# A hybrid decoder layer on one core: order of the weight loads of the pair blocks, engines of the last norm, place of one attention mask

## The chip, the cores and the metric

The kernel runs on one core of a Trainium2 chip. The metric is the device time of one execution in microseconds (us), smaller is better. A core has five engines that run their own instruction queues side by side: PE (TensorE, matrix products and transposes), DVE (VectorE), ACT (ScalarE), POOL (GpSimd) and SP (SyncE, here only an issuer of DMAs). They wait for each other by semaphores. All data is float32. An fp32 matrix product shows as two PE instructions in the trace, a transpose as one.

## The reference

One layer over 1024 tokens of width 1024:

```
proj  = x @ w_in                       # split into four head groups
y_sb  = stick_breaking_attention       # 4 heads of 64
  z      = q k^T / 8                   # queries of one block of 128, all keys up to the block's end
  sp     = where(key < query, softplus(z), 0)
  log_w  = where(key < query, z - reversed_cumsum(sp), -inf)
  out    = exp(log_w) v
y_da  = differential attention         # 4 heads, softmax twice, with a position bias
y_sc  = short gated convolution
y_rw  = RWKV-7 time mixing             # a linear recurrence with a 64x64 state, 4 heads
x1    = LayerNorm(alpha x + concat(y) @ w_out)
ffn   = for each token its two best of 16 experts, weighted by gates
        expert: (silu(x w_g) * (x w_u)) @ w_down,  w_in 1024 x 512, w_down 256 x 1024
out   = LayerNorm(alpha x1 + ffn)
```

alpha is 2^(1/4).

## The kernel before

**The queues.** Each engine has one program. For the middle part (attention, RWKV, output projection, router) a planner in the kernel, `make_plan`, writes the order of each engine's steps ahead of time: every step has an engine, a cost in us and the steps it depends on, and the planner takes, greedily, the step that can start first, with ranks for ties and a rule that keeps RWKV ahead of the attention (`RW_SHARE`). The costs it uses are estimates in the code; changing one changes the order in which the queues are written.

**Stick-breaking attention** (`sb`, 8 query blocks x 4 heads = 32 items, two heads make a pair). The PE step `z` (`sb_scores`, L1549) computes the scores of both heads of a pair into two PSUM tiles. ACT step `a` (L785, L788, L790) computes ln(1+exp(-|z|)). DVE step `l1` adds max(z,0) (L1129) and zeroes the masked part of the last 128 columns with the matrix SL (L1130); `l2` is the reversed cumulative sum (L1133); `l3` subtracts it from z (L1135) and adds NEGD to the last 128 columns (L1136; NEGD is 0 below the diagonal and -1e30 on and above it). ACT step `e` takes exp (L846), PE transposes the weights (L1386), ACT copies them (L807), PE multiplies them with v (L1594). From query block 4 on, the scores of the next pair wait until `l3` of both heads of this pair is done, since they are written to the same PSUM. RWKV products (L1492) with their evacuations on DVE (L1084 to L1108) and ACT (L824) are planned between these.

**The experts.** Blocks 0 to 15 are one expert each with 128 places. Further tokens go to pair blocks (16 to 29): 64 places of one expert and 64 of another, so a pair block needs two weight loads: `loads_of(b)` is `[2b-16, 2b-15]`. Only as many pair blocks run as the routing fills; here 16 to 19 do, so there are 24 loads, 0 to 23. A load is 2 MiB for the first product (`load_up`) and 1 MiB for the second (`load_down`). There are `WS` = 5 places for weights: load n goes where load n-5 was, when the block that used it has done its first product (`up_done`) or its second (`down_done`). The PE order is: transpose of h of block b, turn of the gathered rows of block b+2, first product of b+1, second product of b. The result rows of a block (512 KiB) are written to DRAM by `store_y(b)`. All loads and stores are issued by SP, in order, each behind its own wait. For blocks 0 to 15 the order is load b+5, store b. For the pair blocks (L638 on) it is: the stores 11 and 12, then loads 16 and 17; the stores 13 and 14, then loads 18 and 19; store 15, then 20 and 21; store 16, then 22 and 23; store 17, and so on. The rows of x1 for a block are gathered by POOL (L693).

**The end.** When all rows are stored, for each of eight tiles of 128 tokens POOL gathers the two expert rows of each token (L710), ACT scales the first by its gate (L948), DVE adds the second (L1374), adds alpha x1 (L1375), takes mean and variance (L1171, L1174, L1175), ACT computes 1/sqrt (L830, L832), the shift (L834) and applies both (L837), DVE multiplies the gain (L1165), POOL adds the bias (L719), SP stores the tile (L655). `normalise` and `row_stats` are the same helpers that the first norm uses.

Of the kernel before, what the change touches and what calls it, by code (L numbers as in the profile page):

```python
# [107 lines left out]
def layer_kernel(nc, x, w_in, w_out, da_lambda, da_subln, sc_conv, rw_mu, rw_vecs, rw_w_up, rw_a_up, rw_g_up,  # L108
# [3 lines left out]
    with ctx:  # L112
# [51 lines left out]
        def Q(i):  # L164
# [16 lines left out]
            y_zero y_scaled fin_stat fin_norm fin_gain fin_ready out_st gb_in ids_ready vchain achain pchain""".split()  # L181
# [151 lines left out]
        def make_plan():  # L333
# [36 lines left out]
            for it in range(NI):  # L370
# [5 lines left out]
                if kind == "sb":  # L376
                    if it % 2 == 0:
                        back = 2 if i < 4 else 1
                        add("pe", ("z", it), n / 500 + 0.2, ("l3", it - 2 * back + 1) if it >= 2 * back else None)
                    add("act", ("a", it), 3 * sca(n) + 0.2, ("z", 2 * pair), ("l3", two_ago) if it >= 2 else None)  # L380
                    add("dve", ("l1", it), vec(n) + 0.5, ("a", it), freed)
                    add("dve", ("l2", it), vec(n) + 0.1, ("l1", it))
                    add("dve", ("l3", it), vec(n) + 0.4, ("l2", it))
                    add("act", ("e", it), sca(n), ("l3", it))
                    weights = ("e", it)
                else:
                    for m in range(2):
                        back = 2 if i < 4 and it - 2 >= NSB else 1
                        used = [("l3", NSB - 2), ("l3", NSB - 1)] if it - back < NSB else [("p", it - back, 0), ("p", it - back, 1)]
                        if m == 0:  # L390
                            add("pe", ("s", it), n / 500 + 0.2, *used)
# [135 lines left out]
        def _(sp):  # L527
# [108 lines left out]
            for load in range(WS, NE):  # L636
                load_up(load, load)
                load_down(load, load)  # L638
                store_y(load - WS)
            used = used_blocks(sp)  # L640
            for b in range(NE, BLOCKS):
                for done in {NE: [NE - 5, NE - 4], NE + 1: [NE - 3, NE - 2]}.get(b, [b - 3]):
                    with when_used(sp, used, done) if done >= NE else nullcontext():
                        store_y(done)
                with when_used(sp, used, b):
                    for load in loads_of(b):
                        e = sp.value_load(ids[0:1, load - NE:load - NE + 1], min_val=0, max_val=NE - 1)
                        load_up(load, e)
                        load_down(load, e)
            for b in range(BLOCKS - 3, BLOCKS):  # L650
                with when_used(sp, used, b):
                    store_y(b)
            for i in range(NT):
# [5 lines left out]
        def _(pool):  # L659
# [45 lines left out]

            def token_rows(i):
                if i >= 4:
                    pool.wait_ge(S["fin_stat"], i - 3)
                for s in range(2):
                    pool.indirect_dma_start(sum_bufs(i)[s], None, y_d[:, :],  # L710
                                            bass.IndirectOffsetOnAxis(ap=slots[:, s, i:i + 1], axis=0)).then_inc(yg_in[i % 4], 16)

            for i in range(4):
                token_rows(i)
            for i in range(NT):
                if i + 4 < NT:
                    token_rows(i + 4)
                pool.wait_ge(S["fin_gain"], i + 1)
                pool.tensor_tensor(x1[:, i, :], x1[:, i, :], gb[:, 3, :], ALU.add).then_inc(S["fin_ready"], 1)  # L719

        @block.scalar
        def _(act):
# [191 lines left out]
            def turned_h(b):  # L914
# [2 lines left out]
                    act.wait_ge(S["down_done"], b - 1)  # L917
                A(hTb[b % 2], bank[6][:, 0:FE].rearrange("p (k t) -> p k t", t=P), ACT.Copy).then_inc(S["h_tev"], 1)

            xg_copy(0)  # L920
            xg_copy(1)
            gate_exp(0)
            for b in range(NE):
                if b == NE - 2:
                    used = used_blocks(act)
                turned_h(b)
                with when_used(act, used, b + 2) if b + 2 >= NE else nullcontext():
                    xg_copy(b + 2)
                with when_used(act, used, b + 1) if b + 1 >= NE else nullcontext():
                    gate_exp(b + 1)  # L930
                down_half(b)
            for b in range(NE, BLOCKS):
                with when_used(act, used, b):
                    turned_h(b)
# [7 lines left out]
                    down_half(b)  # L942


            def scale_rows(i):
                act.wait_ge(yg_in[i % 4], 32 * (i // 4 + 1))
                ya, _ = sum_bufs(i)
                A(ya, ya, ACT.Copy, scale=gates[:, 0, i:i + 1]).then_inc(S["y_scaled"], 1)  # L948

            scale_rows(0)  # L950
            for i in range(NT):
                if i + 1 < NT:
                    scale_rows(i + 1)
                normalise(i, S["fin_stat"], S["fin_norm"])

        @block.vector
        def _(v):
# [163 lines left out]
            def stick(it, step):  # L1121

                _, i, hh = items[it]
                n, p, q0 = (i + 1) * P, it % 2, i * P
# [12 lines left out]

            def logits(it, m):

# [227 lines left out]
                    down_half(b)  # L1367


            for i in range(NT):  # L1370
                v.wait_ge(S["y_scaled"], i + 1)
                ya, yb2 = sum_bufs(i)
                s = x1[:, i, :]
                link(STT(ya, yb2, gates[:, 1, i:i + 1], ya, ALU.mult, ALU.add))  # L1374
                link(STT(s, s, ALPHA, ya, ALU.mult, ALU.add))  # L1375
                row_stats(i, S["fin_stat"])
                if i >= 1:
                    gain(i - 1, 1, S["fin_norm"], S["fin_gain"])
            gain(NT - 1, 1, S["fin_norm"], S["fin_gain"])

        @block.tensor
        def _(pe):
# [156 lines left out]
            def sb_scores(it):  # L1539
# [5 lines left out]
                for c in range(0, n, 512):  # L1545
                    e = min(n, c + 512)
                    for h in range(2):
                        hs = slice(HD * h, HD * h + HD)
                        last = MM(sb_score(it + h)[:, c:e], qk[hs, j, i * P:(i + 1) * P], qk[hs, 2 + j, c:e], start=True, stop=True)  # L1549
# [206 lines left out]
```

## Time and profile before

| | |
|---|---|
| median of three runs | 1256.6 us (1253.85 to 1259.67) |
| the profiled execution | 1258.11 us, of which the span from first to last instruction is 1256.1 us |
| busy share of the span | PE 85%, DVE 49%, ACT 30%, POOL 10% |
| mean granted PE clock | 0.927 |
| chain that ended last, shares | PE 66%, DVE 22%, DMA 5%, ACT 3%, issue 2% |

The span falls into stages: input projections until about 393 us; stick-breaking attention between RWKV products, 393 to 592; differential attention with the rest of RWKV, to 667; output projection, first norm and router, to 865; counting of tokens, to 915; the expert blocks 0 to 15, to about 1117, and the pair blocks, to 1178; the sum of the expert rows and the last norm, to 1256.

Busy time says how long an engine had an instruction in work. The chain of waits goes back from the last instruction to what released it, and so on; only time on that chain is time of the kernel. In a row of a timeline the first number is the start in us from the span's start, the second the duration in us, and what stands in brackets is how long the engine had been idle, and who released it.

### The profile page before, as it was taken

Reading aid. Unit: us, or ns where it says so; the run is one execution under the profiler, and the core shown is the slowest. Engines: PE = TensorE matmul, PEld = TensorE weight load, DVE = VectorE, ACT = ScalarE, POOL = GpSimd, SP = SyncE. Lnnn points to the kernel's source line nnn. Section 1 sums busy time; section 2 is a strip of 40 time slices with the busy share of each in tenths; the row PEclk is TensorE's granted clock in tenths of the full one; section 3 lists DMA queues with packets and bytes.
Section 4 is the critical chain, followed back from the end, with each engine's and each line's share of the span. In section 5 each row is a group of like instructions: output and inputs, shape, how many; then the busy total and the mean of one; then the engine's idle time right before and its main releaser. Section 6 shows DMA issues by size and latency. Waiting matters only on the chain.

```text
span 1256.1 us, 18555 instructions
## 1 busy us (share of the span) xinstructions
PE 1073.2 (85%) x7700; PEld 596.6 (47%) x7700; DVE 614.1 (49%) x1035; ACT 381.7 (30%) x728; POOL 119.9 (10%) x91
## 2 busy tenths in 40 slices
PE   7999999999998988888998999996289999976400
PEld 4444444444445777666774445564244444432100
DVE  2131493460004978688797678522622232222197
ACT  0000220210003665565465465532021221211042
POOL 0021000100001000010100001010010000000174
PEclk9999979999999999899998999997589999988755
DMA  7281101001100000000007100054449998699262
GB/s 240 83 312 47 34 17 35 16 0 34 50 1 2 3 2 3 2 3 2 3 3 287 65 17 18 34 218 150 181 163 368 346 357 325 243 372 370 98 232 110
DMA packets 54439, 152.21 MB, mean 121 GB/s; under 512 B 8108, under 2 KB 32973, under 8 KB 47693
## 3 DMA queue, kind: packets, MB, share of 16 engines
q1 hardware_dynamic: 49164, 132.05, 28.5%
q0 software_dynamic: 5184, 18.88, 4.1%
q8 instruction: 67, 1.10, 0.4%
q14 instruction: 24, 0.19, 0.0%
HBM read 123.91 MB, written 27.00 MB: 120 GB/s over the span
## 4 chain that ended last, share of the span: by engine, by line
PE 66%; DVE 22%; DMA 5%; ACT 3%; issue 2%; SPq 1%; POOL 0%; POOLq 0%; DVEq 0%; ACTq 0%
PE pb L1416 23%; PE pb L1685 10%; PE pb L1626 8%; PE pb L1492 6%; PE pb L1411 4%; PE pb L1386 3%; DVE arena L1133 3%; DVE mixT L1342 2%; PE pz L1565 2%; PE pz L1386 2%; DVE arena L1375 2%; DMA mid<-in_moe_w_in 2%; DVE arena L1129 1%; PE pz L1549 1%; PE pb L1594 1%
## 5 line engine op out<-in xcount | busy, mean ns | idle before, releaser
L1416 PE MATMUL pb<-arena 128*128 128x512 f32 x672 | 291.9, 596 | 1.8 <-DVE arena L978 1.8
L1416 PEld LDWEIGHTS pb<-arena 128*128 128x128 f32 x672 | 127.9, 191 | 162.7 <-issue 161.6
L1492 PE MATMUL pb<-arena 64*64 64x64 f32 x2944 | 111.5, 226 | 14.8 <-DVE arena L1090 5.5
L1626 PE MATMUL pb<-mid,mixT 128*128 128x512 f32 x256 | 120.5, 606 | 1.3 <-DMA mid<-in_w_out 1.3
L1492 PEld LDWEIGHTS pb<-arena 64*64 64x64 f32 x2944 | 99.3, 139 | 34.7 <-issue 10.4
L1340 DVE TENSOR_SCALAR mixT<-mixT 128x256 f32<-128x256 f32 x20 | 5.9, 294 | 195.2 <-ACT mixT L906 195.2
L1685 PE MATMUL pb<-mid,mixT 128*128 128x512 f32 (+1 forms) x160 | 67.4, 636 | 13.4 <-DMA mid<-in_moe_w_in 6.7
L740 ACT ACTIVATE mid<-pb 128x512 f32<-128x512 f32 x26 | 15.5, 597 | 185.2 <-PE pb L1416 185.2
L1386 PE MATMUL pb<-cst,arena 128*128 128x128 f32 x352 | 60.5, 288 | 9.6 <-POOL arena L686 6.7
L1626 PEld LDWEIGHTS pb<-mid,mixT 128*128 128x128 f32 x256 | 46.2, 194 | 46.4 <-issue 45.7
L807 ACT ACTIVATE arena<-pb 128x512 f32<-128x512 f32 (+3 forms) x96 | 46.4, 483 | 55.2 <-PE pb L1386 55.0
L1386 PEld LDWEIGHTS pb<-cst,arena 128*128 128x128 f32 x352 | 40.5, 143 | 32.3 <-issue 15.8
L1411 PE MATMUL pb<-arena 128*128 128x512 f32 x128 | 55.3, 592 | 0.0
L798 ACT ACTIVATE arena<-pz,stat 128x128 f32<-128x128 f32 (+7 forms) x64 | 47.0, 739 | 21.6 <-DVE stat L1148 21.3
L906 ACT ACTIVATE mixT<-pb 128x256 f32<-128x256 f32 x20 | 7.7, 383 | 141.4 <-PE pb L1685 141.4
L1148 DVE TENSOR_REDUCE stat<-pz 128x1 f32<-128x128 f32 (+7 forms) x64 | 48.5, 758 | 2.2
L1685 PEld LDWEIGHTS pb<-mid,mixT 128*128 128x128 f32 (+1 forms) x160 | 25.4, 179 | 44.4 <-issue 44.4
L1133 DVE TENSOR_TENSOR_SCAN arena<-cst,arena 128x128 f32<-128x128 f32 (+7 forms) x32 | 44.2, 1380 | 0.2
L679 POOL TENSOR_TENSOR arena<-arena,cst 128x256 f32<-128x256 f32 x8 | 7.7, 965 | 375.4 <-DVE arena L1086 375.4
L1162 DVE MEMSET mid<- 128x128 f32 x1 | 0.2, 165 | 88.6 <-PE pb L1416 88.6
L1565 PE MATMUL pz<-qk 32*128 32x512 f32 (+3 forms) x192 | 40.2, 529 | 2.5 <-DVE arena L1136 1.2
L1685 PE MATMUL pb<-vt,mixT 128*128 128x512 f32 (+1 forms) x80 | 39.0, 646 | 3.1 <-DMA arena<-in_moe_w_in 3.1
(242 smaller groups left out, 1596.6 us busy)
## 6 DMA issues: line engine op xcount, KB each, us to landing
mid<-in_moe_w_in SPq DMA_DIRECT2D x10, 2048.0 KB, 12.6
arena<-in_w_in SPq DMA_DIRECT2D x21, 512.0 KB, 3.9
vt<-in_moe_w_in SPq DMA_DIRECT2D x5, 2048.0 KB, 12.2
arena<-in_moe_w_in SPq DMA_DIRECT2D x5, 2048.0 KB, 12.3
mid<-in_moe_w_down SPq DMA_DIRECT2D x10, 1024.0 KB, 9.6
y_d<-mixT SPq DMA_DIRECT2D x20, 512.0 KB, 6.5
arena<-in_moe_w_down SPq DMA_DIRECT2D x9, 1024.0 KB, 7.1
qk<-in_moe_w_in SPq DMA_DIRECT2D x8, 1024.0 KB, 12.3
```

The source lines that it names most:

```text
L798: A((bufS, bufE)[m][p][:, 0:n], da_logits(it, m), ACT.Exp, bias=stat[:, 16 + 4 * p + m:17 + 4 * p + m], accum_out=stat[:, 18 + 4 * p + m:1 ...
L807: A(bufT[p][:, k0:k1, :], bank[4][:, 0:(k1 - k0) * P].rearrange("p (k t) -> p k t", t=P), ACT.Copy).then_inc(S["at_wT"], 1)
L1133: link(V.tensor_tensor_scan(bufE[p][:, rev], cst[:, ONES, 0:1].to_broadcast([P, n]), bufS[p][:, rev], 0.0, ALU.mult, ALU.add))
L1148: V.tensor_reduce(stat[:, 16 + 4 * p + m:17 + 4 * p + m], z, AX.X, ALU.max, negate=True).then_inc(S["da_max"], 1)
L1342: V.reciprocal(e, e).then_inc(S["gate_step"], 1)
L1386: return nc.tensor.transpose(o, i, C(IDENT))
L1411: last = MM(o, xT[:, k, t * P:(t + 1) * P], wv[:, k, :], start=k == 0, stop=k == KD - 1)
L1416: last = MM(o, wring[:, t % 4, k, :], xT[:, k, half * 512:(half + 1) * 512], start=k == 0, stop=k == KD - 1)
L1492: mm = MM(o[hs, q, :], lhs, rhs, start=first, stop=final)
L1565: last = MM(da_logits(it, m)[:, c:e], qk[lo:lo + 32, 4 + j, i * P:(i + 1) * P], qk[lo:lo + 32, 6 + j, c:e], start=True, stop=True)
L1626: last = MM(bank[6 + c], mixT[:, k, i * P:(i + 1) * P], wout[k][:, c * 512:(c + 1) * 512], start=n == 0, stop=n == 7)
L1685: last = MM(bank[4 + b % 2][rows, :], xgT[b % 2][:, k, rows], up_rows(load, k), start=k == 0, stop=k == KD - 1)
```

## The change

Three edits.

1. SP's order in the pair blocks. Each load stands in the queue right behind the previous one, and the store of block b stands behind the load that takes the place of block b's (last) load.
2. The end. ACT multiplies x1 by alpha during blocks 2 to 9, one tile of 128 rows a block. POOL only gathers. For each tile DVE does two operations, x1 += gate * row; ACT takes the mean (a copy that sums), the negative mean, the sum of squares, and 1/sqrt; DVE applies norm, gain and bias in two operations. For the last tile DVE takes mean and variance with the helper of before, before it finishes tile 6.
3. The mask of the stick-breaking attention. PE adds NEGD to the last 128 columns of the scores by a product with the identity, accumulated in PSUM; the two DVE operations on those columns go. The planner's costs change with it: `z` + 0.5, `l1` - 0.4, `l3` - 0.35 us.

```diff
-                        add("pe", ("z", it), n / 500 + 0.2, ...)
+                        add("pe", ("z", it), n / 500 + 0.7, ...)
-                    add("dve", ("l1", it), vec(n) + 0.5, ("a", it), freed)
+                    add("dve", ("l1", it), vec(n) + 0.1, ("a", it), freed)
-                    add("dve", ("l3", it), vec(n) + 0.4, ("l2", it))
+                    add("dve", ("l3", it), vec(n) + 0.05, ("l2", it))
...
+            stored = NE - WS
             for b in range(NE, BLOCKS):
-                for done in {NE: [NE - 5, NE - 4], NE + 1: [NE - 3, NE - 2]}.get(b, [b - 3]):
-                    with when_used(sp, used, done) if done >= NE else nullcontext():
-                        store_y(done)
-                with when_used(sp, used, b):
-                    for load in loads_of(b):
+                for load in loads_of(b):
+                    with when_used(sp, used, b):
                         e = sp.value_load(...)
                         load_up(load, e)
                         load_down(load, e)
-            for b in range(BLOCKS - 3, BLOCKS):
+                    if block_of(load - WS) == stored:
+                        with when_used(sp, used, stored) if stored >= NE else nullcontext():
+                            store_y(stored)
+                        stored += 1
+            for b in range(stored, BLOCKS):
...
             def token_rows(i):
                 if i >= 4:
-                    pool.wait_ge(S["fin_stat"], i - 3)
+                    pool.wait_ge(S["fin_sum"], i - 3)
...
-            for i in range(4):
+            for i in range(NT):
                 token_rows(i)
-            for i in range(NT):
-                if i + 4 < NT:
-                    token_rows(i + 4)
-                pool.wait_ge(S["fin_gain"], i + 1)
-                pool.tensor_tensor(x1[:, i, :], x1[:, i, :], gb[:, 3, :], ALU.add).then_inc(S["fin_ready"], 1)
...
+            def scale_x1(i):
+                act.wait_ge(S["x1_st"], 16 * NT)
+                A(x1[:, i, :], x1[:, i, :], ACT.Copy, scale=ALPHA).then_inc(S["x1_scaled"], 1)
...
                 down_half(b)
+                if 2 <= b < 2 + NT:
+                    scale_x1(b - 2)
...
+                if i < NT - 1:
+                    act.wait_ge(S["fin_sum"], i + 1)
+                    step_on(A(junk, x1[:, i, :], ACT.Copy, accum_out=mean))
+                    step_on(A(minus, mean, ACT.Copy, scale=-1.0 / D))
+                    step_on(A(junk, x1[:, i, :], ACT.Square, bias=minus, accum_out=var))
+                    step_on(A(rstd, var, ACT.Ln, bias=small[:, 34:35], scale=1.0 / D))
+                else:
+                    act.wait_ge(S["fin_stat"], 1)
+                    step_on(A(rstd, var, ACT.Ln, bias=small[:, 34:35]))
+                A(rstd, rstd, ACT.Exp, scale=-0.5).then_inc(S["fin_norm"], 1)
...
-                    link(TT(bufS[p][:, q0:n], bufS[p][:, q0:n], C(SL), ALU.mult))
...
-                    link(TT(bufS[p][:, 0:n], sb_score(it), bufE[p][:, 0:n], ALU.subtract))
-                    TT(bufS[p][:, q0:n], bufS[p][:, q0:n], C(NEGD), ALU.add).then_inc(S["sb_log"], 1)
+                    TT(bufS[p][:, 0:n], sb_score(it), bufE[p][:, 0:n], ALU.subtract).then_inc(S["sb_log"], 1)
...
+            def add_rows(i):
+                v.wait_ge(yg_in[i % 4], 32 * (i // 4 + 1))
+                s = x1[:, i, :]
+                for n, y in enumerate(sum_bufs(i)):
+                    last = STT(s, y, gates[:, n, i:i + 1], s, ALU.mult, ALU.add)
...
+            def finish(i):
+                mean, var, minus, rstd = fin_stat(i)
+                v.wait_ge(S["fin_norm"], i + 1)
+                link(STT(x1[:, i, :], x1[:, i, :], minus, gb[:, 2, :], ALU.add, ALU.mult))
+                STT(x1[:, i, :], x1[:, i, :], rstd, gb[:, 3, :], ALU.mult, ALU.add).then_inc(S["fin_ready"], 1)
+            v.wait_ge(S["x1_scaled"], NT)
             for i in range(NT):
+                add_rows(i)
+                if i == NT - 1:
+                    v.wait_ge(S["fin_sum"], NT)
+                    row_stats(i, S["fin_stat"])
                 if i >= 1:
+                    finish(i - 1)
+            finish(NT - 1)
...
-                        last = MM(sb_score(it + h)[:, c:e], ..., start=True, stop=True)
-                        if e == n:
-                            last.then_inc(S["sb_z"], 1)
+                        MM(sb_score(it + h)[:, c:e], ..., start=True, stop=e < n)
+                for h in range(2):
+                    MM(sb_score(it + h)[:, n - P:n], C(IDENT), C(NEGD), start=False, stop=True).then_inc(S["sb_z"], 1)
```

## Rows read from the trace of the kernel before

**Rows 1.** The stage of stick-breaking attention: us, busy us of PE, PEld, DVE, ACT, POOL; clock, DMA, GB/s

```profile
393.00:592.00 199.00, 168.56 (x3522) 136.62 (x3520) 165.01 (x292) 116.55 (x205) 15.81 (x18) 0.97 0.01 3
```

**Rows 2.** Groups of instructions, 393 to 592 us: busy us, mean ns | idle before

```profile
L1130 DVE TENSOR_TENSOR arena<-arena,cst 128x128 f32<-128x128 f32 x32 | 10.2, 317 | 1.1
L1136 DVE TENSOR_TENSOR arena<-arena,cst 128x128 f32<-128x128 f32 x32 | 9.9, 310 | 1.1
L1594 PE MATMUL pb<-arena,vt 128*64 128x128 f32 x256 | 17.8, 284 | 2.8 <-ACT arena L807 2.8
```

**Rows 3.** Chain of waits, 393 to 592 us: start, us, what

```profile
402.61 0.30 DVE arena L1130
...
549.41 2.04 PE pz L1549 x8
```

**Rows 4.** Who waited for whom, 393 to 592 us: us, times, longest

```profile
PE pz L1549 <- DVE arena L1136: 4.6, 4, 1.9
```

**Rows 5.** SP's DMA issues in order of time

```profile
1069.63 12.09 SPq L613 DMA_DIRECT2D y_d<-mixT  x2
1082.62 0.36 SPq L604 DMA_DIRECT2D arena<-in_moe_w_in  x1
...
1106.11 0.34 SPq L604 DMA_DIRECT2D mid<-in_moe_w_in  x1
...
1117.04 0.33 SPq L613 DMA_DIRECT2D y_d<-mixT  x1
...
1136.60 0.33 SPq L609 DMA_DIRECT2D arena<-in_moe_w_down  x1
```

**Rows 6.** Short windows of the same stretch: us, PE clock, DMA share, GB/s

```profile
1056.00:1068.00 12.00, 1.00 0.65 231
1068.00:1080.00 12.00, 1.00 0.23 87
...
1140.00:1150.00 10.00, 0.83 1.01 404
```

**Rows 7.** Chain of waits, 1094 us to the end

```profile
1093.87 6.87 PE pb L1685 x16
...
1108.57 15.46 DMA qk<-in_moe_w_in
...
1132.99 3.45 PE pz L1708 x16
...
1141.11 19.13 DMA mid<-in_moe_w_in
1160.47 9.40 PE pb L1685 x32
```

**Rows 8.** Timeline of the end: start, us, engine, line

```profile
1191.94 1.15 ACT L948 ACTIVATE mixT<-mixT,gates 128x1024 f32<-128x1024 f32 x1 [13.30 <-DMA mixT<-y_d,slots]
...
1194.44 1.22 DVE L1375 SCALAR_TENSOR_TENSOR arena<-arena,mixT 128x1024 f32<-128x1024 f32 x1
...
1197.33 1.27 DVE L1374 SCALAR_TENSOR_TENSOR mixT<-mixT,gates 128x1024 f32<-128x1024 f32 x1
1197.45 0.29 ACT L830 ACTIVATE stat<-stat,small 128x1 f32<-128x1 f32 x1 [0.98 <-DVE stat L1175]
1197.68 1.74 POOL L710 DMA_INDIRECT mixT<-y_d,slots  x1 [2.48 <-DVE stat L1175]
...
1202.84 3.31 POOL L719 TENSOR_TENSOR arena<-arena,qk 128x1024 f32<-128x1024 f32 x1 [2.16 <-DVE arena L1165]
...
1203.98 3.25 DVE L1375 SCALAR_TENSOR_TENSOR arena<-arena,mixT 128x1024 f32<-128x1024 f32 x1
...
1207.27 1.29 DVE L1171 BATCH_NORM_STATS2 stat<-arena 128x6 f32<-128x512 f32 x2
...
1250.51 2.34 POOL L719 TENSOR_TENSOR arena<-arena,qk 128x1024 f32<-128x1024 f32 x1 [1.16 <-DVE arena L1165]
```

**Rows 9.** ACT line L798: duration ns min/median/max, first and last start

```profile
L798 ACT ACTIVATION_READ_ACCUMULATOR arena<-pz,stat x64: 191/201/233, 593.5 to 799.8; 128x1 f32 x64
```

More of the change, by code:

```diff
@@ L180, in layer_kernel @@
             slot_hot slot_sum up_done exp_g gate_step gated h_t h_tev down_done y_ev xg_t xg_tev
-            y_zero y_scaled fin_stat fin_norm fin_gain fin_ready out_st gb_in ids_ready vchain achain pchain""".split()
+            y_zero x1_scaled fin_sum fin_stat fin_norm fin_ready out_st gb_in ids_ready vchain achain pchain""".split()
         S = {n: sem(n) for n in names}
@@ L378, in make_plan @@
                         back = 2 if i < 4 else 1
-                        add("pe", ("z", it), n / 500 + 0.2, ("l3", it - 2 * back + 1) if it >= 2 * back else None)
+                        add("pe", ("z", it), n / 500 + 0.7, ("l3", it - 2 * back + 1) if it >= 2 * back else None)
                     add("act", ("a", it), 3 * sca(n) + 0.2, ("z", 2 * pair), ("l3", two_ago) if it >= 2 else None)
-                    add("dve", ("l1", it), vec(n) + 0.5, ("a", it), freed)
+                    add("dve", ("l1", it), vec(n) + 0.1, ("a", it), freed)
                     add("dve", ("l2", it), vec(n) + 0.1, ("l1", it))
-                    add("dve", ("l3", it), vec(n) + 0.4, ("l2", it))
+                    add("dve", ("l3", it), vec(n) + 0.05, ("l2", it))
                     add("act", ("e", it), sca(n), ("l3", it))
@@ L942, in _, with step_on @@
                     down_half(b)
[L945 to L950, printed above, removed]
-            for i in range(NT):
-                if i + 1 < NT:
-                    scale_rows(i + 1)
-                normalise(i, S["fin_stat"], S["fin_norm"])
+            def step_on(ins):
+                ins.then_inc(S["achain"], 1)
+                links[0] += 1
+                act.wait_ge(S["achain"], links[0])
+            for i in range(NT):
+                mean, var, minus, rstd = fin_stat(i)
+                junk = pz[i % 2][:, :]
+                if i >= 4:
+                    act.wait_ge(S["fin_ready"], i - 3)
+                if i < NT - 1:
[8 more added lines that the diff above has]
+                A(rstd, rstd, ACT.Exp, scale=-0.5).then_inc(S["fin_norm"], 1)
         @block.vector
@@ L1123, in stick @@
                 _, i, hh = items[it]
-                n, p, q0 = (i + 1) * P, it % 2, i * P
+                n, p = (i + 1) * P, it % 2
                 if step == "l1":
@@ L1367, in _ @@
                     down_half(b)
-            for i in range(NT):
[L1371 to L1376, printed above, removed]
+            def add_rows(i):
[3 more added lines that the diff above has]
+                    last = STT(s, y, gates[:, n, i:i + 1], s, ALU.mult, ALU.add)
+                    if n == 0:
+                        link(last)
+                last.then_inc(S["fin_sum"], 1)
+            def finish(i):
+                mean, var, minus, rstd = fin_stat(i)
+                v.wait_ge(S["fin_norm"], i + 1)
+                link(STT(x1[:, i, :], x1[:, i, :], minus, gb[:, 2, :], ALU.add, ALU.mult))
+                STT(x1[:, i, :], x1[:, i, :], rstd, gb[:, 3, :], ALU.mult, ALU.add).then_inc(S["fin_ready"], 1)
+            v.wait_ge(S["x1_scaled"], NT)
+            for i in range(NT):
+                add_rows(i)
+                if i == NT - 1:
+                    v.wait_ge(S["fin_sum"], NT)
+                    row_stats(i, S["fin_stat"])
                 if i >= 1:
-                    gain(i - 1, 1, S["fin_norm"], S["fin_gain"])
-            gain(NT - 1, 1, S["fin_norm"], S["fin_gain"])
+                    finish(i - 1)
+            finish(NT - 1)
         @block.tensor
@@ L1548, in sb_scores @@
                         hs = slice(HD * h, HD * h + HD)
-                        last = MM(sb_score(it + h)[:, c:e], qk[hs, j, i * P:(i + 1) * P], qk[hs, 2 + j, c:e], start=True, stop=True)
-                        if e == n:
-                            last.then_inc(S["sb_z"], 1)
+                        MM(sb_score(it + h)[:, c:e], qk[hs, j, i * P:(i + 1) * P], qk[hs, 2 + j, c:e], start=True, stop=e < n)
+                for h in range(2):
+                    MM(sb_score(it + h)[:, n - P:n], C(IDENT), C(NEGD), start=False, stop=True).then_inc(S["sb_z"], 1)
             def da_scores(it):
```

## The prediction, written before the change was run

> **What bounds the kernel now.** I read the page's shares of the chain first, then the kernel stage by stage (busy time of the engines in windows), then for each edit the view that shows its own place: groups and chain for the attention, SP's issues and the DMA share for the pair blocks, the timeline for the end.
>
> Between 393 and 592 us two engines are nearly full: PE works 168.6 of 199 us and DVE 165.0 [rows 1]. Neither is the bound alone; the chain goes back and forth between the RWKV products on PE and the attention's operations on DVE. In the pair blocks PE waits for weights: its last wait there, before the first product of block 19, follows 19.13 us of a load of 2 MiB that was issued at 1141.11 [rows 7]. That load did not take 19 us by itself. The DMA engines move 404 GB/s at a share of 1.01 in the middle of it [rows 6], so it stood behind others, and it is the bytes that are late. But shortly before, from 1056 to 1080, the share was 0.65 and 0.23 [rows 6]: the transfers had nothing to do, because SP stood before store 12 (issued 11.76 us after store 11, a 12.09 us piece with its issue) with loads 16 and 17 behind it until 1082.62 [rows 5]. In the end PE does nothing and DVE works without a pause in a period of 7.36 us a tile, where one operation, L1375, takes 3.25 us though the same operation on the same shape took 1.22 at the first tile [rows 8].
>
> **The pair blocks.** The clock of this part is the block: 11.76 us, a store each [rows 5]. With the new order load 16 goes out when block 11 has given its place free, behind store 10, about 1059 instead of 1082.62, then one load per block. The idle DMA time of [rows 6] is 0.35 x 12 + 0.77 x 12 = 13.4 us, and some 2 to 3 us more before load 18 went out at 1106.11 [rows 5] (an estimate from the waits around it). What of it comes back is set by when places fall free, so I replay the queue. Store 15 keeps its time, 1117.0 [rows 5]; loads 16 to 19 have landed, load 20's first part too; its second part and load 21's first follow at 1116.2 and 1118.3. They, store 15 and the gather of a block are 4.2 MB, 10.4 us at 404 GB/s, and have landed by 1129. Block 17 then starts at once, at about 1117.6 (before, its product waited for a load until 1124.03, 1108.57 + 15.46 [rows 7], 6.5 us), and block 16 ends 11.8 us after block 15, at about 1128.3: a first product is 6.87 us, a second 3.45 [rows 7], the turns the rest. Then SP issues load 21's second part, store 16 and the first and second part of load 22, and the first of load 23, all by 1132. That is 6.5 MiB or 6.8 MB, 16.9 us: 1145.2. Before, the same five started at 1136.60 [rows 5] and load 23 ended at 1160.24 [rows 7], 23.6 us later; of the 6.7 us more, 2.7 were transfers still queued, and the last 4 are what load 23's second part and the landing add. So the first product of block 19 starts near 1149.2 instead of 1160.47: **11 us** less. The work behind it is unchanged: 9.40 us for the product in place of 6.87 [rows 7], since PE has waited before it in both.
>
> For the bounds: if all 16 us of idle DMA time came back it would be 16; if block 17 or 18 waited for weights still, each us of it is lost, and a wait as long as block 17's of before (6.5) leaves some 4. The stores move behind loads. Store 16 is then behind one transfer of 1 MiB, 2.6 us; the copy of results that needs its buffer comes 20 us later. What is queued behind the loads' own waits on SP are only stores, and they are needed by POOL at the very end alone. Neither costs.
>
> **The multiplication by alpha on ACT** is 8 operations of 1.15 us [rows 8], one in each of blocks 2 to 9. It stands before ACT's copy of the turned h, which PE needs some 7 us later (the first product lies between), and ACT is busy about 3 of the 11.76 us: nothing. Were there no cover, it would be 9 us.
>
> **The end.** DVE before, per tile: 1.28 + 3.25 + 1.29 + 0.21 + 0.15 + 1.22 us, with gaps 7.36. The 3.25 (1203.98 to 1207.23) stand beside POOL's addition (1202.84 to 1206.15), and after its end the operation has just its 1.1 us to go [rows 8]: it waited for POOL. With no POOL arithmetic left I take 1.28 for every DVE operation with a gate or a statistic as its scalar. After: four of them, 5.12, with 0.04 gaps 5.28 us a tile. ACT per tile: a copy 1.15, its accumulator read 0.20 [rows 9], a small copy 0.29, the square 1.2 and 0.20, then 0.29 and 0.20, with gaps 3.7 us. It is under DVE's period, so DVE stays the bound, except once at the start. From the landing of tile 0's rows (zero here): tile 0 summed at 2.65, tile 1 (lands 3.4, as before) at 6.05, tile 0's statistics at 6.45, its two operations until 9.1. The sum of tile i then starts at 9.15 + 5.28 (i - 2), that of tile 7 ends at 38.2, its statistics on DVE take 1.75 (L1171 is 1.29 of it [rows 8]), tile 6 is finished at 42.6, tile 7 at 45.2. The last store and what follows it took 3.25 us after POOL's last operation (1252.85 to 1256.1 [rows 8]). Sum 48.5. Before, from 1191.94 to 1256.1: 64.2. **15.7 us** less. The waits that DVE gives up go to nobody: next late would be ACT at 3.7, then the gathers at 2.5 us of POOL each tile.
>
> The bounds: 17.5 if the statistics of the first tile hid too; 7.5 if the gathers are late (a rival, below). The trace shows POOL's gather taking 1.74 us instead of 0.93 when it runs beside L1374 [rows 8], so DVE's operations hold it up somewhat, while L1374 itself stays at 1.27. The Trainium skill (SBUF — State Buffer, section "SBUF: two separate sides") says that DVE operations with two SBUF inputs and POOL operations that read SBUF take one port pair in turn, the loser blocked for the whole instruction. By that rule, the trace agrees for L1375 against L719 (1.22 against 3.25), and the edit removes every such pair.
>
> **The attention.** DVE loses 32 operations of 0.317 and 32 of 0.310 us, with their gaps 22.3 us in all [rows 2]. PE gains 32 products of 128 x 128, two instructions each. The nearest row is L1594: its 256 instructions come in pairs for two heads, 284 ns each with overlap, and a group of 28 of them takes 1.75 us in the timeline, 0.125 us a pair; the new ones follow each other, so 64 x 0.125 = 8 us (by its busy time of 17.8 us for 256 it would be 4.5 [rows 2]). On the chain between 393 and 592 lie 22 pieces of L1130 with 7.0 us and 21 of L1136 with 3.4 us [rows 3]: 10.4 us. On it lie also 15 pieces of scores (L1549), and each is now 0.5 us longer, 7.5. That gives 3. The other way: PE's 168.6 become 176.6, and its idle 30.4 us, a good third of it waits for DVE operations, shrink by what DVE is relieved of, 22.3 in 165 or 14% of the traffic, and more since waits grow steeply in a full queue; a third off gives 10 - 8 = 2 us. I take **3 us**. Both ends: all of the removed DVE time on the chain and the products beside other waits, 15 less; no DVE time gained and every product on the chain, 8 more. The planner writes other orders with its new costs; its costs of before were further from the rows (0.5 for the second mask operation and gap, 0.35 measured), so I see no bias, and 8 us to either side as its scatter is my choice, from the longest single waits of the stage, 1 to 2 us each [rows 4], a handful of them. What is gained here passes on: what follows, to 865, is PE work nearly without gaps.
>
> **The sum.** 1258.1 - 11 - 15.7 - 3 = 1228.4 us for the profiled execution. It stands 1.5 us above the median of the three runs (1256.6), so 1227.
>
> **Rivals.**
> *The gathers starve* (chance 0.11). DVE now runs two-input operations back to back with gaps of 0.04 us. If POOL could write the descriptors of the gathers of tiles 4 to 7 only when DVE stops, DVE would stop once, before tile 4, for the issue and landing of its rows, about 2.5 + 5.2 us, and the others would follow at 2.5 a tile. For: 1.74 beside L1374. Against: it did get through then, within one operation [rows 8]. The end gives 8 instead of 15.7: 1235. The Trainium skill (SBUF — State Buffer, the same section) describes such a starvation of DMAs from POOL's queue, under operations of DVE that use both ports.
> *The weights come no earlier* (0.10). The bytes are the same and the DMA engines run full; if transfers of loads 21 to 23 are held by places (their issue waits for blocks 16 and 17) more than I reckon, or blocks 17 and 18 wait, 4 us remain of 11: 1234.
> *The attention gives nothing or loses* (0.10): PE is the fuller engine and gets 8 us more: 1227 + 3 + 8 = 1238. *It gives more* (0.10): 15 less, 1215.
> *Slower than before* (0.03): the new order puts the scores with their masks ahead of RWKV products that could have run. PE works its queue in order, and the scores of a pair wait until `l3` of the pair before is done. In the four such matmul waits of before it stood 4.6 us, 1.9 at most [rows 4]. If it stood the whole run of an item's DVE steps at each of 16 pairs, 3.4 us on average and 54 in all, the attention would cost more than the 27 us that the two other edits give: 1256.6 - 27 + 54 = 1284. From 1.7 us a pair it decides. Against: the planner has the pair's dependence in its list.
> *The forecast* (0.56), own range 1219 to 1235.
>
> Neither a worse attention nor one other miss alone brings it above 1240; the range 1211 to 1241 leaves out the slower case, two misses together and part of the gains. A difference of 0.5% (6.3 us) is about what can be told from none. Faster by more: 0.95; within: 0.03; slower: 0.02, which is the last rival, less what of it stays within.
>
> **What would show it.** Pair blocks: SP's load 16 near 1059 and no window below a share of 0.8 from 1044 to 1104, both less the attention's gain; the last load's landing to the start of block 19's product 11 us earlier against store 10. End: no DVE operation over 1.4 us, period 5.3 us, first landing to end 48 to 49 us. Attention: 393 to the start of the differential attention about 196 us. Wrong would be: a DVE wait for gathered rows after tile 3; a wait of PE for weights before block 17 or 18; PE waits for L1135 longer than those for L1136 before.

## The result, and the profile after

The changed kernel takes 1219.22 us (median of 4 runs, 1213.13 to 1221.84), the kernel before 1255.26 us beside it (median of 4). The ratio is 0.9718 (95% interval 0.9686 to 0.9751), so it is 2.8% faster. Forecast were 1227 us and a range of 1211 to 1241. The profiled execution took 1221.84 us with a span of 1219.9; that of before had 1256.1, so 36.2 us of span are to be placed. All medians, ratios and intervals go by the fast executions alone; a few took two to three times as long and are left out.

Three marks split it: store 10, the last before the two orders of SP part, the issue of store 19, the last of the experts, and the first use of the gathered rows.

| stretch | before | after | difference |
|---|---|---|---|
| start to store 10 | 1057.87 | 1049.05 | -8.8 |
| store 10 to store 19 | 120.9 | 110.7 | -10.2 |
| store 19 to the first gathered rows | 13.2 | 13.9 | +0.7 |
| first gathered rows to the end | 64.2 | 46.3 | -17.9 |

SP's issues after, in order of time (the answer to [rows 5]); the first store is number 10:

```profile
1049.05 0.33 SPq L613 DMA_DIRECT2D y_d<-mixT  x1
1051.47 0.35 SPq L604 DMA_DIRECT2D arena<-in_moe_w_in  x1
...
1108.23 0.33 SPq L613 DMA_DIRECT2D y_d<-mixT  x1
1109.40 0.33 SPq L604 DMA_DIRECT2D arena<-in_moe_w_in  x1
...
1119.38 0.33 SPq L609 DMA_DIRECT2D arena<-in_moe_w_down  x1
1119.97 0.33 SPq L613 DMA_DIRECT2D y_d<-mixT  x1
1121.48 0.34 SPq L604 DMA_DIRECT2D mid<-in_moe_w_in  x1
...
1124.03 0.33 SPq L604 DMA_DIRECT2D mid<-in_moe_w_in  x1
```

Load 16 goes out 2.4 us behind store 10, where before 24.75 us lay between them; the last first-product load, 23, goes out at 1124.03, 75.0 us behind store 10 (83.2 before). The DMA share in windows of the same stretch (us, PE clock, share, GB/s):

```profile
1047.00:1059.00 12.00, 1.00 0.96 357
1059.00:1071.00 12.00, 1.00 0.96 354
1071.00:1083.00 12.00, 1.00 0.95 357
...
1107.00:1112.00 5.00, 1.00 0.82 250
...
1117.00:1121.00 4.00, 1.00 0.61 197
...
1131.00:1141.00 10.00, 0.74 1.01 424
1141.00:1151.00 10.00, 0.75 0.09 35
```

The hole of 0.65 and 0.23 is gone [rows 6]; small ones are left at 1107 and 1117, and then the DMA engines are full again until 1141. Store 16 goes out at 1119.97, right behind load 21: in the pair blocks a store stands behind the load that takes the place of the block's first load, not of its last. The chain of waits shows what that costs PE (the answer to [rows 7]):

```profile
1124.03 17.23 DMA mid<-in_moe_w_in
1141.51 9.31 PE pb L1711 x32
```

and the list of waits from 1085 us on (us, times, longest) has the whole of it:

```profile
PE pb L1711 <- DMA mid<-in_moe_w_in: 7.6, 1, 7.6
...
DVE arena L1386 <- DMA mixT<-y_d,slots: 15.1, 2, 13.9
...
PE pb L1711 <- DMA arena<-in_moe_w_in: 2.1, 1, 2.1
```

So PE still waits 7.6 us before block 19 and 2.1 us before block 18. The DVE waits for gathered rows are two, the 13.9 us before tile 0 and 1.2 before tile 1; none came later.

One period of the end, timeline (the answer to [rows 8]):

```profile
1185.03 1.03 ACT L961 ACTIVATE pz<-arena 128x1024 f32<-128x1024 f32 x1 [1.81 <-DVE arena L1386]
1185.27 1.74 POOL L712 DMA_INDIRECT mixT<-y_d,slots  x1 [1.97 <-DVE arena L1386]
...
1187.43 2.60 DVE L1386 SCALAR_TENSOR_TENSOR arena<-mixT,gates,arena 128x1024 f32<-128x1024 f32 x2
...
1188.04 0.20 ACT L968 ACTIVATE stat<-stat 128x1 f32<-128x1 f32 x1
1189.95 1.28 DVE L1394 SCALAR_TENSOR_TENSOR arena<-arena,stat,qk 128x1024 f32<-128x1024 f32 x1
...
1191.26 1.28 DVE L1395 SCALAR_TENSOR_TENSOR arena<-arena,stat,qk 128x1024 f32<-128x1024 f32 x1
...
1192.46 2.60 DVE L1386 SCALAR_TENSOR_TENSOR arena<-mixT,gates,arena 128x1024 f32<-128x1024 f32 x2
```

The two sums start at 1187.43 and again at 1192.46: 5.03 us a tile instead of 7.36. No single DVE operation is longer than 1.29 (2.60 is the time of two). ACT is through after 3.2 us (1185.03 to 1188.24) and waits 1.8.

The attention: busy us of PE, weight loads, DVE, ACT and POOL in 393 to 592 us, after (the answer to [rows 1]), and the group of the mask products:

```profile
393.00:592.00 199.00, 177.62 (x3640) 144.79 (x3636) 143.08 (x232) 116.47 (x204) 14.49 (x18) 0.97 0.01 3
```

```profile
L1577 PE MATMUL pz<-cst 128*128 128x128 f32 x64 | 11.4, 300 | 0.0
```

PE does 9 us more in the same time, DVE 22 us less. PE is now the fuller engine by far. The window does not hold the same work in both kernels: with the new order the differential attention starts at 608.17 instead of 591.86, and RWKV is further on.

### The profile page after: what moved, and what is told of

Its sections match the earlier page's. It is cut to its first block, busy times and chain, and to the rows that moved or that the text cites. A ratio compares the mean times of both kernels' runs of the same rounds, so it can differ in the third digit from the quotient of the medians.

```text
span 1219.9 us, 18618 instructions
## 1 busy us (share of the span) xinstructions
PE 1080.0 (89%) x7764; PEld 605.1 (50%) x7764; DVE 580.5 (48%) x951; ACT 386.4 (32%) x747; POOL 93.4 (8%) x83
## 3 DMA queue, kind: packets, MB, share of 16 engines
q1 hardware_dynamic: 49164, 132.05, 29.7%
## 4 chain that ended last, share of the span: by engine, by line
PE 75%; DVE 17%; DMA 4%; ACT 2%; issue 2%; SPq 1%; POOL 0%; POOLq 0%; DVEq 0%; ACTq 0%
PE pb L1442 24%; PE pb L1711 11%; PE pb L1652 9%; PE pb L1518 8%; PE pb L1437 5%; PE pb L1412 4%; PE pz L1591 2%; DVE mixT L1354 2%; PE pb L1620 2%; PE pz L1412 2%; DVE arena L1146 2%; PE pz L1671 2%; DVE arena L1386 1%; DMA mid<-in_moe_w_in 1%; PE pz L1575 1%
## 5 line engine op out<-in xcount | busy, mean ns | idle before, releaser
L737 ACT ACTIVATE mid<-pb 128x512 f32<-128x512 f32 x26 | 15.5, 598 | 186.5 <-PE pb L1442 186.5
L1160 DVE TENSOR_REDUCE stat<-pz 128x1 f32<-128x128 f32 (+7 forms) x64 | 48.5, 758 | 2.2
L737 ACT ACTIVATE qk<-pb 128x512 f32<-128x512 f32 x16 | 9.6, 597 | 103.7 <-PE pb L1442 103.7
L1620 PE MATMUL pb<-arena,vt 128*64 128x128 f32 x576 | 40.8, 289 | 0.0
## 6 DMA issues: line engine op xcount, KB each, us to landing
arena<-in_moe_w_in SPq DMA_DIRECT2D x5, 2048.0 KB, 13.2
qk<-in_moe_w_in SPq DMA_DIRECT2D x8, 1024.0 KB, 11.3
```

Source lines behind the costliest of these rows:

```text
L1160: V.tensor_reduce(stat[:, 16 + 4 * p + m:17 + 4 * p + m], z, AX.X, ALU.max, negate=True).then_inc(S["da_max"], 1)
L1620: last = MM(bank[5][HD * h:HD * h + HD, (q % 2) * P:(q % 2 + 1) * P], vt[:, k, v0 + h * HD:v0 + (h + 1) * HD], bufT[h][:, k, :], start=k = ...
```

## The experiments

Ratios are to the kernel before on the same chip, with 95% intervals in brackets, and "us less" is worked out from the ratio. "Store 10" is its time in the profiled execution: all that the attention edit can change lies before it. In the kernel before and the three experiments that run the same program up to the experts it stands at 1057.87, 1056.50, 1054.64 and 1058.82, so one profile tells it to some 4 us. Most of that scatter lies ahead of the attention: the last product of the input projections ends between 387.1 and 390.8 us in these four. The sharper mark in the traces is the stretch from that end to the first product of the experts:

| kernel | stretch, us | less than before |
|---|---|---|
| before, and the three with the same program there | 524.6 to 525.4 | |
| the new order without the mask product | 523.2 | 1.8 |
| the mask product in the old order | 515.5 | 9.5 |
| the mask product in the new order (edit 3 alone, the changed kernel twice, both split kernels) | 515.2 to 515.9 | 9.5 |
| the product twice, two traces | 519.8, 521.4 | 5.2, 3.6 |
| no mask at all | 505.5 | 19.5 |

**Edit 3 alone** (`e_mask`).

> Edit 3 alone (mask product on PE, two DVE operations less, the planner's new costs), pair blocks and end as before. The changed kernel reached the experts 8.8 us earlier than before. Theory A: this is the attention edit alone, 7 to 11 us under before (about 1246 to 1249). Rival: part of it is scatter of the run that was profiled; then it is 0 to 5 us.

Measured: 1244.82 us, ratio 0.9930 (0.9905 to 0.9954), 8.8 us less. Store 10 at 1046.25, and 9.8 us less in the stretch. The attention edit gives about 9 us by itself; I had put 3.

**The mask product in the old order** (`e_mask_oldorder`): edit 3 without the three changed planner costs.

```diff
                     for h in range(2):
+                        MM(sb_score(it + h)[:, c:e], ..., start=True, stop=e < n)
+                for h in range(2):
+                    MM(sb_score(it + h)[:, n - P:n], C(IDENT), C(NEGD), start=False, stop=True).then_inc(S["sb_z"], 1)
# and the DVE operations of SL and NEGD removed; make_plan as before
```

> The mask product and the two DVE operations less, but the planner keeps its old costs, so every queue has the order of before. Theory A (relief of DVE gives it, the order is neutral): as much as edit 3 whole, 7 to 11 us under before. Theory B (the new order gives it): 0 to 3 us under before, since PE gets 8 us more work.

Measured: 1244.80 us, 0.9928 (0.9903 to 0.9953), 9.0 us less, store 10 at 1046.58. Theory A: all of it is there without any new order, in the times and in the stretch.

**The new order without the mask product** (`e_order_only`): the three costs alone.

> The operations of before in the order that the new costs give. Theory A: within 3 us of before. Theory B: 5 us or more under before. If it is slower, the order fits only the lighter DVE.

Measured: 1252.20 us, 0.9984 (0.9968 to 0.9999), 2.0 us less, store 10 at 1053.58. The order alone is worth about 2 us (by the interval 0.1 to 4, by the stretch 1.8) and nothing that can be seen beside the product. Theory B falls.

**No mask at all** (`e_no_mask`): the kernel before with the two DVE operations taken out and no product added, so that it leaves out the mask. It still runs four pair blocks, 20 stores in all.

> The kernel before without any mask in the stick-breaking attention: the two DVE operations are left out and no product takes their place, so later keys are not masked; costs and orders of before. With the mask product it was 9 us under before. Theory A: the relief of DVE is worth 14 to 18 us and the product costs 5 to 8 of them, so this stands 14 to 18 us under before (about 1238 to 1241). Rival (the product costs nothing, as PE waits there anyway): 8 to 11 us under before.

Measured: 1238.08 us, 0.9862 (0.9834 to 0.9890), 17.3 us less (14 to 21 by the interval); store 10 at 1036.30. So 22.3 us of DVE work taken out bring 17 us by the times and 19.5 by the stretch, and the product takes back 17.3 - 9.0 = 8.3 of them by the times (10.3 by store 10, 10.0 by the stretch). Theory A, at the upper end or above it for both. The busy times in 393 to 592 us, first without a mask:

```profile
393.00:592.00 199.00, 178.95 (x3828) 146.76 (x3824) 156.02 (x269) 123.41 (x228) 15.71 (x18) 0.97 0.01 3
```

then with the product in the old order:

```profile
393.00:592.00 199.00, 179.62 (x3691) 146.67 (x3691) 151.74 (x250) 119.75 (x213) 15.68 (x18) 0.98 0.01 3
```

Both stand at 179 to 180 us of PE in 199, where it was 168.6 before. The relieved DVE lets PE be busy 10 us more; in the first kernel these are RWKV products and scores of later items (3828 instructions instead of 3522; from 575.8 us on the differential attention is in the window), in the second part of them are masks. What PE waited for in 393 to 592 us (us, times, longest), first in the kernel before:

```profile
PE pb L1492 <- DVE arena L1090: 4.7, 7, 1.4
PE pb L1492 <- DVE mid L1108: 4.5, 4, 1.9
PE pb L1492 <- DVE arena L1095: 3.2, 4, 1.1
```

then without a mask (two lines of code less stand before the RWKV products, so L1490 is the same line):

```profile
PE pb L1490 <- DVE mid L1108: 5.1, 6, 2.0
PE pb L1490 <- DVE arena L1090: 3.2, 5, 1.4
PE pb L1490 <- DVE arena L1095: 1.7, 3, 0.8
```

With the smaller groups, the waits of RWKV products for their evacuations on DVE fall from 18.5 to 12.1 us, and those of scores for `l3` from 5.8 to 2.3. L1108 has no part in it.

**The product twice** (`e_mask_twice`, `e_mask_twice_b`: one kernel, measured twice; the second time on the same chip as the changed kernel).

```diff
                 for h in range(2):
+                    MM(sb_score(it + h)[:, n - P:n], C(IDENT), C(NEGD), start=False, stop=False)
                     MM(sb_score(it + h)[:, n - P:n], C(IDENT), C(NEGD), start=False, stop=True).then_inc(S["sb_z"], 1)
```

> The changed kernel with each mask product done twice (NEGD added twice; the weights stay zero, so the output is the same). It measures the product's price: 32 more products, 8 us of PE at 0.125 us an instruction. Theory A (the stage is bound by PE by now): 6 to 9 us over the changed kernel. Rival (PE's waits absorb them): 0 to 3 us.

> The doubled mask product again, now beside the changed kernel on one chip. The first time it stood at 0.9762 of before, the changed kernel at 0.9718 in another call. Theory A (price of a product is its PE time): 5 to 8 us over the changed kernel. Rival (absorbed by waits): under 3 us.

Measured: 1223.59 us, 0.9762 (0.9733 to 0.9791), and 1224.53 us, 0.9758 (0.9738 to 0.9778), beside 1220.25 us, 0.9721 (0.9701 to 0.9741) of the changed kernel (`after_same`). 4.3 to 5.5 us more for 8 us of PE work; store 10 at 1054.52 and 1051.77, against 1049.05 and 1046.85. The times alone leave the absorption open, since the intervals overlap (0.9738 against 0.9741). The stretch does not: it is 4.3 and 5.9 us longer than the changed kernel's, where five traces with one product agree within 0.7. So more than half of the 8 us of these products is on the path. That adding the first product costs 10.0 us of stretch and the second about 5 is beyond that scatter; why the two differ stays open.

> The changed kernel once more, beside the three others of this call, so that they are compared on one chip: 1217 to 1221 where before stands at 1255, a ratio of 0.970 to 0.974.

**Edit 1 alone** (`e_pair`).

> Edit 1 alone (loads of the pair blocks as their places fall free). Theory A (late bytes): 10 to 11 us under before, block 19's first product 10 to 11 us closer to store 10, with PE's one wait for weights left there. Rival (the bytes come no earlier): 4 us.

Measured: 1244.28 us, 0.9920 (0.9895 to 0.9946), 10.0 us less. Store 10 to store 19 takes 108.1 us instead of 120.9. Its chain of waits in the pair blocks:

```profile
1123.22 3.46 PE pz L1710 x16
1131.23 15.67 DMA mid<-in_moe_w_in
1147.14 8.54 PE pb L1687 x32
```

Block 19 starts 90.6 us behind store 10 instead of 102.6, still right behind a transfer: the bytes come earlier, and PE with them.

**The loads split** (`e_split_loads`; `e_split_nest` has POOL's nested waits too).

```diff
-                    with when_used(sp, used, b):
-                        ...
-                        load_up(load, e)
-                        load_down(load, e)
...
+            for c in range(NE - WS, BLOCKS + 1):
+                for load in loads_from(c):               # whose place block c has used
+                    with when_used(sp, used, block_of(load)):
+                        load_up(load, id_of(load))
+                if c == NE - WS:
+                    continue
+                for load in loads_from(c - 1):
+                    with when_used(sp, used, block_of(load)):
+                        load_down(load, id_of(load))
+                with when_used(sp, used, c - 1) if c - 1 >= NE else nullcontext():
+                    store_y(c - 1)
```

```diff
-            for b in range(NE - 2, BLOCKS):
-                with when_used(pool, used, b) if b >= NE else nullcontext():
+            with ExitStack() as nest:
+                for b in range(NE - 2, BLOCKS):
+                    if b >= NE:
+                        nest.enter_context(when_used(pool, used, b))
                     pool.wait_ge(y_st[b % 2], 16 * (b // 2 + 1))
```

> The changed kernel with the loads of the pair blocks split: the first-product part of a load goes out when the place is free after the first product (load 22 before load 20's second part, load 23 before load 21's second part), and POOL's waits for the stores nested, so that unused pair blocks cost one branch and not ten. Theory A (block 19's product waits 7.6 us for bytes that stood behind second parts and places): that wait goes, 8 us less, and the gathers start some 2 us earlier: 9 to 11 us under the changed kernel. Rival (bandwidth alone bounds the pair blocks): 0 to 3 us.

> The changed kernel with the split loads of the pair blocks alone, POOL's waits as in the changed kernel. In the run with both, store 10 to store 19 took 98.9 us against 110.7, and store 19 to the first gather 5.4 against 7.4. Theory A: the split gives 9 to 12 us under the changed kernel and the nested waits the other 2. Rival: they share the gain evenly.

Measured: with both 1205.64 us, 0.9623 (0.9595 to 0.9651); the split alone 1207.44 us, 0.9631 (0.9607 to 0.9655), against 0.9721 of the changed kernel on the same chip, 11.3 us less. SP's issues with both:

```profile
1101.11 0.34 SPq L604 DMA_DIRECT2D arena<-in_moe_w_in  x1
1102.30 0.33 SPq L604 DMA_DIRECT2D mid<-in_moe_w_in  x1
1104.73 0.33 SPq L609 DMA_DIRECT2D qk<-in_moe_w_down  x1
...
1113.04 0.33 SPq L604 DMA_DIRECT2D mid<-in_moe_w_in  x1
1116.48 0.34 SPq L609 DMA_DIRECT2D arena<-in_moe_w_down  x1
```

and the chain behind them:

```profile
1117.77 7.04 PE pb L1716 x32
1125.58 1.76 DVE mixT L1359
1128.30 0.50 PE pb L1417 x2
1129.02 7.10 PE pb L1716 x32
```

The first parts of loads 21 and 22 go out at 1101.11 and 1102.30, before load 20's second part, and load 23's at 1113.04. No transfer stands in the chain, block 19's product follows block 18's in 11.25 us, and it takes 7.10 us instead of 9.31: PE no longer comes out of a wait, and the granted clock is 1.00 there, where the changed kernel has 0.74 and 0.75 in the windows before and around the product. 7.10 / 0.75 is 9.5, so the clock accounts for it. The 0.75 is a mean: in the changed kernel the clock stands at 0.5 (1.2 GHz) until about 1146 and at 1.00 (2.4 GHz) from there. So the rival that bandwidth alone bounds the pair blocks falls: the bytes fit, their order was wrong. POOL's nested waits show in the trace (store 19 to the first gather 5.35 us instead of 7.4, and 7.3 with the split alone), but the two kernels' intervals overlap: their 2 us are seen in the profile and not proven by the times.

**Edit 2 alone** (`e_end`).

> Edit 2 alone (sums and norm split over DVE and ACT, no arithmetic on POOL, alpha on ACT during blocks 2 to 9). Theory A: 17 to 18 us under before, period 5.0 us a tile. If the multiplications by alpha on ACT are not covered, up to 9 us less gain and a block period over 11.76 us in blocks 2 to 9.

Measured: 1237.66 us, 0.9876 (0.9847 to 0.9905), 15.5 us less by the ratio; from the first gathered rows to the end 45.9 us in its trace. The alpha copies on ACT cost nothing: they run between 960.27 and 1043.7 us, once a block, and store 0 to store 10 takes 117.68 us there and 117.66 before (store 10 to store 19, behind the copies, 120.97 and 120.89).

**The old end with the bias on DVE** (`e_end_bias_dve`).

```diff
-                pool.wait_ge(S["fin_gain"], i + 1)
-                pool.tensor_tensor(x1[:, i, :], x1[:, i, :], gb[:, 3, :], ALU.add).then_inc(S["fin_ready"], 1)
...
+            def gain_bias(i):
+                v.wait_ge(S["fin_norm"], i + 1)
+                link(TT(x1[:, i, :], x1[:, i, :], gb[:, 2, :], ALU.mult))
+                TT(x1[:, i, :], x1[:, i, :], gb[:, 3, :], ALU.add).then_inc(S["fin_ready"], 1)
```

> The end of before, but the bias of the last norm is added by DVE instead of POOL: one operation of 1.22 us more on DVE a tile, and no POOL arithmetic beside it. Theory A (POOL's addition holds DVE up): L1375 falls from 3.25 to 1.22, period 7.36 - 2.03 + 1.24 = 6.6 us, and the last addition is 1.2 instead of 2.3 us: 5 to 7 us under before. Rival (DVE's 3.25 has another cause, the gathers for example): period 8.6 us, 8 us over before.

Measured: 1248.75 us, 0.9963 (0.9940 to 0.9986), 4.6 us less; in its trace 57.1 us from the first gathered rows to the end, 7.1 less than before. One period of its timeline:

```profile
1210.13 1.68 POOL L710 DMA_INDIRECT mixT<-y_d,slots  x1 [3.67 <-DVE stat L1173]
1211.03 1.22 DVE L1371 TENSOR_TENSOR arena<-arena,qk 128x1024 f32<-128x1024 f32 x1
...
1212.17 1.28 DVE L1377 SCALAR_TENSOR_TENSOR mixT<-mixT,gates 128x1024 f32<-128x1024 f32 x1
1213.48 1.23 DVE L1378 SCALAR_TENSOR_TENSOR arena<-arena,mixT 128x1024 f32<-128x1024 f32 x1
```

The operation of 3.25 us takes 1.23, and it takes 1.22 at 1200.29 too, where a gather of POOL runs beside it; the period is 6.60. DVE does one operation more a tile and is faster: POOL's addition was what held it, not the gathers.

## Why the prediction was right, and where it was not

**The end.** Right in cause and kind. The period was reckoned at 5.28 us and is 5.03: DVE's operations last 1.28 as taken, but one that does not depend on the one before starts 1.20 us behind it (1191.26 and 1192.46), and only those that wait for their predecessor start 1.31 apart. I had put a gap behind each. Of the 2.2 us by which 46.3 lies under 48.5, the five periods from tile 2 to tile 7 are 1.2; the sum of tile 2 starts 0.3 earlier (8.82 instead of 9.15), as ACT is done before DVE has summed tile 1; from the sum of tile 7 to DVE's last operation it takes 0.3 less, and what follows that operation 0.3 less (2.96 instead of 3.25). By the times of the edit alone the gain is 15.5, with an interval that holds both 15.7 and 17.9 less the 0.7 before it. The experiment with the bias on DVE shows the step on which the sum stood: 2 us a tile were POOL's. That is shown by one change; what each of the other moves in edit 2 gives by itself was not measured. The Trainium skill (SBUF — State Buffer, section "SBUF: two separate sides") says that of a DVE operation with two SBUF inputs and a POOL operation that reads SBUF the later one is fully blocked; the trace agrees, 3.25 against 1.23 us.

**The starving gathers.** The rival fell. Of each pair of gathers for tiles 5 to 7 the first took 1.74 us beside DVE, the second about 1.02; from tile 2 on all rows had landed in time, and DVE's operations delayed a gather by one operation and no more.

**The pair blocks.** Forecast 11 us, measured 10.0 by the times of the edit alone and 10.2 to 12.8 in the traces. Most of the replay of the queue held: load 16 right behind store 10, store 16 11.74 us behind store 15, the first of the five transfers 70.3 us behind store 10 (reckoned 70.4). From there to the product of block 19 it takes 22.1 us, where I had 20.9. That load 21 would be there for block 18 was wrong by 2.1 us, and a wait of PE before block 18 was one of the signs that I had named for being wrong; I had it landing at 1129, just when it was needed, without a margin. What I did not ask is whether SP's new order was the right one. The same list of places shows that load 22's first part could have gone out some 16 us earlier (56.2 us behind store 10 in the split kernel, 72.4 in the changed one); that was another 11 us.

**The alpha copies** are hidden, as reckoned.

**The attention** is where the prediction went wrong: 3 us forecast, 9 measured. The direction of both terms was right. The price of the product, 7.5 us in the sum, lies between what the two comparisons give, 8.3 to 10.0 and 4.3 to 5.9. The failed term is the relief of DVE: "22 pieces of L1130 with 7.0 us and 21 of L1136 with 3.4 us" on the chain, 10.4 us, taken as all that the removed operations could give. They gave 17.3 by the times and 19.5 in the traces, of 22.3 us of work. The chain names one releaser at each step. In a stage where DVE serves two users, the attention's items and RWKV's evacuations, an operation of one that is not on the chain can still push back an evacuation that is: with the mask gone, PE waited 6.4 us less for RWKV's evacuations, which the edit does not touch, and 3.5 us less for the scores' `l3`. These two are 9.9 us; for the rest of the 17 to 19 us the traces were not taken apart. My other way, a third off PE's idle time, came out as such, from 30.4 to 20.1 us without a mask in 393 to 592, and still gave too little: idle time there is not all that the DVE work cost. The sign that I named, 196 us from 393 to the start of the differential attention, did not come: it is 198.9 us before, 191.7 with the product in the old order, and 215.2 in the changed kernel, since the new order puts RWKV's products first. It was no measure of the gain. The wait on which the slower rival stood is gone: in the changed kernel PE waits for no `l3` in that window, where it waited 4.6 us before. The planner's order, to which I gave 8 us either way, is worth 0 to 2, so that the range allowed for a miss of 6 us was luck: the room was given to another cause.

**The sum.** 11 + 15.7 + 3 = 29.7 against 36.2 in the trace and 35.4 by the ratio; 1219.22 stands at the lower edge of the 1219 to 1235 that the forecast gave itself, and the attention's 9 us in the middle between 3 and the 15 of the rival "it gives more". The three edits alone, by their ratios, give 0.80, 1.24 and 0.70%, in sum 2.74%, and 2.82% together: as far as the intervals, a quarter of a per cent each, can tell, they do not touch each other.

## What to carry to other kernels

Where an engine serves two streams and is nearly full, an operation taken from it can be worth more than its time on the chain of waits: here, at 83% busy, 17 to 19 of 22.3 us, with 10.4 on the chain. Whether the share of busy time or another figure foretells it, one case does not show. When bytes are late, first look for a window before in which the transfers had nothing to do, then write out for each transfer when its place falls free and sort the issues by that; a queue that issues in order makes the early one wait for the late one's place. Count elementwise work on POOL also by what it does to DVE: here one of 3.3 us a tile cost DVE 2 us a tile.

## What the runs showed of the hardware

An ACT copy or square of 128 x 1024 that also sums takes 1.03 to 1.12 us, and 0.19 us for reading the sum. Two DVE operations of 1.28 us start 1.20 us apart when independent and 1.31 when the second waits for the first. A gather issued by POOL takes 0.94 us when no DVE operation with two SBUF inputs runs at its start; one that starts inside such an operation ends 0.82 us behind that operation's end, while the operation stays at 1.28 (in the changed kernel a gather from 1185.27 to 1187.01 against the operation from 1184.91 to 1186.19, and one from 1187.31 to 1188.32 against 1186.23 to 1187.51). A first product that starts after 7.6 us of waiting takes 9.31 us instead of 7.10, at a granted clock of 0.75 in its window instead of 1.00.
